# A two-layer hybrid decoder step: the feed-forward norm's scale moves behind the first matrix, and the matrix in front of each norm finishes bank by bank

## The chip, the cores and the metric

The kernel runs on one core of a Trainium2 chip. The metric is the device time of one execution in microseconds (us), the median of three runs. Engines: PE is TensorE's matmul, PEld its weight load, DVE is VectorE, ACT is ScalarE, POOL is GpSimd, SP issues the weight transfers.

## What is computed

Two layers over 288 token columns (256 of a new sequence, 8 x 4 of running ones). In each layer a half-step SwiGLU feed-forward, a token mixing (SSD branch and dilated attention, merged and multiplied by `w_o`), and a second half-step feed-forward, each behind an RMS norm:

```python
def rmsnorm(x, g):
    xf = x.astype(jnp.float32)
    y = xf * lax.rsqrt(jnp.mean(xf * xf, axis=-1, keepdims=True) + NORM_EPS)
    return (y * g.astype(jnp.float32)).astype(x.dtype)

def swiglu(x, w13, w2):
    a, b = jnp.split(x @ w13, 2, axis=-1)
    return (jax.nn.silu(a) * b) @ w2

    x = x + FFN_RES * swiglu(rmsnorm(x, f1n), f1w13, f1w2)
    mix, ... = token_mixing(rmsnorm(x, mn), ...)      # ends in merged @ w_o
    x = x + mix
    x = x + FFN_RES * swiglu(rmsnorm(x, f2n), f2w13, f2w2)
```

The width is 1024 (8 tiles of 128 rows), the inner width of a feed-forward 2816 (22 tiles), all in float32. The root mean square is one number for each token column, so it can be divided out before or after a product with `w13`.

## The kernel before

Activations stand feature by token: `x` is 128 partitions x 8 tiles x 288 columns. Each product of float32 numbers is made of three matmuls on a rounded high part and a low remainder: high weight by high input, high weight by low input, low weight by high input (`product`, lines 1415 to 1417, 128x128 by 128x288).

Weights come in **units** of 128 x 2048 numbers (1 MB), two to a **pair**, slot 0 and slot 1. Each slot has one buffer for the raw weights (`w_raw`), the high part (`w_hi`) and the low part (`w_lo`). The life of a unit: SP loads `w_raw` as soon as the unit before it in the slot has its `w_lo`; ACT copies it to `w_hi` (`high_unit`, line 672) once the load has landed and PE is through with the slot's unit before (`unit_done`); DVE, or POOL in the token mixing, subtracts to `w_lo` (`low_unit`, line 923 or 1336); PE waits for `lo_ready` and uses it in 48 matmuls. There is no second `w_hi` or `w_lo` in a slot, so a unit's preparation starts when the unit before it in its slot is used up.

A feed-forward is 11 pairs of `w13` (`panels`: slot 0 makes 256 columns of the gate half in output banks 0 and 1, slot 1 the same of the other half in banks 2 and 3; ACT takes the first with Silu, DVE multiplies the second in and splits the result) and six pairs of `w2` (`rows`: all eight output banks add up over the whole matrix; a unit holds two row tiles, and for each of them all eight banks get their three matmuls). The sixth pair of `w2` is the tail: each of its units has one row tile, so 24 matmuls. After it `add_to_x` adds the eight banks to `x` in four instructions of two tiles (line 985).

A norm stands between two such matrices: ACT squares `x` (line 679), PE adds the squares over partitions with a matrix of ones (line 1500, 16 instructions), ACT takes the root (line 683), DVE the reciprocal (line 954) and multiplies `x` by gain and reciprocal into `full` (line 958, one instruction a tile); part by part (two tiles) ACT rounds to `u_hi` (line 689) and DVE subtracts to `u_lo` (line 950). PE's first unit of the next matrix takes the four parts as they come. Norm 1 is in front of the first feed-forward, norm 2 in front of the token mixing, norm 3 in front of the second feed-forward; the final norm is a separate, plain one. Ahead of norm 1 PE also turns the layer's vectors of gains (line 1516), and DVE copies them (lines 1011 and 1012).

What sets the order: each engine's program is written out by hand and each engine runs its own strictly in order; semaphores tie them. At the end of a feed-forward ACT's program has the `w_hi` of the next matrix's first unit, then the norm; DVE's has the `w_lo` of that unit, then the additions to `x`. In front of norm 3 POOL makes the `w_lo` of the first pair of `w13`.

Of the kernel before, what the change touches and what calls it, by code (L numbers as in the profile page):

```python
# [23 lines left out]
P = 128  # L24
# [159 lines left out]
def trunk(nc, x_prompt, x_sample, cache_kv_w128, cache_kv_w512, cache_kv_w2048, state_conv, state_ssm,  # L184
# [163 lines left out]
    with ExitStack() as ctx:  # L348
# [23 lines left out]
        row_evac = sem("row_evac", ROWS, 4)  # L372

# [289 lines left out]
        def _(act):  # L663
# [49 lines left out]
            with act.Fori(0, DEPTH) as l:  # L713
                m = l * PAIRS

                act.wait_ge(x_first.sem, 4)
                norm(l, 1, R_W2B - ROWS, m)
# [186 lines left out]
                norm(l, 3, R_WO, m + M_W13B)  # L904
# [14 lines left out]
        def _(dve):  # L919
# [61 lines left out]
            def add_to_x(l, m_end, factor):  # L981

                wait(dve, unit_done[1], l, m_end)
                for o in range(0, KD, 2):
                    dve.scalar_tensor_tensor(out=x[:, o:o + 2, :], in0=ps[:, o:o + 2, 0:T], scalar=factor,
                                             in1=x[:, o:o + 2, :], op0=ALU.mult, op1=ALU.add)\
                        .then_inc(row_evac.sem, 1)
# [19 lines left out]
            with dve.Fori(0, DEPTH) as l:  # L1007
# [325 lines left out]
        def _(pool):  # L1333
# [32 lines left out]
            with pool.Fori(0, DEPTH) as l:  # L1366
# [44 lines left out]
        def _(pe):  # L1411
# [23 lines left out]
            def panels(l, m0, e0, n, norm=None):  # L1435

                settle(pe)
                with pe.Fori(0, n) as i:
                    for s in range(2):
                        pe.wait_ge(evac[s].sem, l * EVACS + (e0 + 1 + i))  # L1440
                        panel_unit(s, l * PAIRS + (m0 + i), None if s else norm)
# [14 lines left out]
            def rows(l, m0, n, hi, lo, ready, tail=0, low_banks=None):  # L1456
# [39 lines left out]
            def norm(l, n):  # L1496
                for o in range(4):
                    wait(pe, squared, l, 4 * n - 3 + o)
                    for k in (2 * o, 2 * o + 1):
                        last = pe.matmul(ps[:, 0, 0:T], ones, full[:, k, :], start=(k == 0), stop=(k == KD - 1))  # L1500
# [39 lines left out]
            with pe.Fori(0, DEPTH) as l:  # L1540
                m = l * PAIRS
                norm(l, 1)
# [320 lines left out]
                for n in range(2 * PAIRS_WO):  # L1863
                    wait(pe, merged_ready, l, n + 1)
                    row_unit(n % 2, m + (M_WO + n // 2), 2 * n, 2, mg_hi, mg_lo, n == 0, n == 2 * PAIRS_WO - 1)
                norm(l, 3)
                wait(pe, row_evac, l, R_WO + 4)
# [53 lines left out]
```

## Time and profile before

| | |
|---|---|
| median of three runs | 2479.61 us (2478.8 to 2480.71) |
| span of the profiled execution | 2479.5 us |
| PE busy | 2237.7 us, 90% of the span |
| PEld busy | 2079.1 us, 84% |
| DVE busy | 1291.6 us, 52% |
| ACT busy | 985.0 us, 40% |
| POOL busy | 417.0 us, 17% |
| chain that ended last | PE 72%, DVE 11%, PEld 5%, ACT 4% |

The profiled execution is as long as the median of the runs. The page's part 5 lists the costliest groups of instructions with the idle time ahead of them on their engine; a timeline lists the instructions of a stretch, each with the idle time before it and what ended that.

### The profile page before, as it was taken

The numbers are of one execution on the slowest core, as the hardware profiler recorded it, in microseconds if no ns is written. First come the engines' busy times: TensorE is split into PE (matmuls) and PEld (weight loads), VectorE is DVE, ScalarE is ACT, GpSimd is POOL, SyncE is SP. The second block draws the span as 40 slices with busy tenths as digits, with TensorE's granted clock in tenths as the row PEclk, the third lists the DMA queues.
The fourth block names the chain that finished last, engine by engine and source line by source line (L and its number), as shares of the span: only waits on it lengthen the run. The fifth ranks groups of instructions, "written<-read, shape, count | busy, mean of one in ns | idle before, by whom it ended". The sixth has DMA issues, their size and how long they took to land.

```text
span 2479.5 us, 38482 instructions
## 1 busy us (share of the span) xinstructions
PE 2237.7 (90%) x15036; PEld 2079.1 (84%) x15036; DVE 1291.6 (52%) x1936; ACT 985.0 (40%) x1121; POOL 417.0 (17%) x162
## 2 busy tenths in 40 slices
PE   7999899988898888899989989999798889869996
PEld 5999889976677788799889989898677778869996
DVE  3553546665656472454355453576665663544543
ACT  3552434253333432454255434343432334325532
POOL 2000002211222355200000000121122223640000
PEclk9999989789888889999999999897988889989998
DMA  7444543413433333344444437442233332434441
GB/s 200 160 165 139 177 149 123 132 52 103 123 92 105 96 103 126 124 158 152 155 129 159 160 120 206 137 132 84 84 99 98 105 115 71 150 107 141 162 157 65
DMA packets 258231, 317.05 MB, mean 128 GB/s; under 512 B 9070, under 2 KB 232846, under 8 KB 258010
## 3 DMA queue, kind: packets, MB, share of 16 engines
q1 hardware_dynamic: 249656, 287.92, 36.4%
q0 software_dynamic: 7776, 26.73, 3.6%
q8 instruction: 76, 1.25, 0.2%
q10 hardware_dynamic: 680, 0.80, 0.1%
q14 instruction: 43, 0.35, 0.0%
HBM read 291.44 MB, written 26.33 MB: 128 GB/s over the span
## 4 chain that ended last, share of the span: by engine, by line
PE 72%; DVE 11%; PEld 5%; ACT 4%; issue 3%; POOL 3%; DVEq 1%; DMA 1%; SPq 0%; PEldq 0%; ACTq 0%; POOLq 0%
PE ps L1415 18%; PE ps L1417 17%; PE ps L1416 17%; PE ps L1516 4%; POOL w_lo L1336 3%; PE ps L1836 2%; PE ps L1832 2%; ACT w_hi L672 2%; DVE a_tri L1207 2%; DVE w_lo L923 1%; PE ps L1779 1%; PEld ps L1415 1%; PEld ps L1691 1%; PE ps L1500 1%; PEld ps L1417 1%
## 5 line engine op out<-in xcount | busy, mean ns | idle before, releaser
L1415 PE MATMUL ps<-u_hi,w_hi 128*128 128x288 f32 x2736 | 866.5, 317 | 50.0 <-DVE u_lo L950 39.7
L1416 PE MATMUL ps<-u_lo,w_hi 128*128 128x288 f32 x2736 | 848.3, 310 | 0.0
L1417 PE MATMUL ps<-u_hi,w_lo 128*128 128x288 f32 x2736 | 845.1, 309 | 0.0
L672 ACT ACTIVATE w_hi<-w_raw 128x2048 fp32r<-128x2048 f32 x249 | 476.2, 1912 | 660.7 <-PE ps L1417 634.8
L923 DVE TENSOR_TENSOR w_lo<-w_raw,w_hi 128x2048 fp32r<-128x2048 f32 x172 | 394.3, 2292 | 547.2 <-ACT w_hi L672 547.1
L1415 PEld LDWEIGHTS ps<-u_hi,w_hi 128*128 128x128 f32 x2736 | 554.7, 203 | 57.3 <-issue 53.7
L1416 PEld LDWEIGHTS ps<-u_lo,w_hi 128*128 128x128 f32 x2736 | 555.8, 203 | 0.5
L1417 PEld LDWEIGHTS ps<-u_hi,w_lo 128*128 128x128 f32 x2736 | 554.8, 203 | 0.0
L1336 POOL TENSOR_TENSOR w_lo<-w_raw,w_hi 128x2048 fp32r<-128x2048 f32 x77 | 358.0, 4649 | 626.0 <-ACT w_hi L672 625.8
L1415 PE MATMUL ps<-h_hi,w_hi 128*128 (+1 forms) x704 | 209.2, 297 | 14.6 <-DVE w_lo L923 14.6
L1417 PE MATMUL ps<-h_hi,w_lo 128*128 (+1 forms) x704 | 207.9, 295 | 0.0
L1416 PE MATMUL ps<-h_lo,w_hi 128*128 (+1 forms) x704 | 207.8, 295 | 0.0
L1415 PEld LDWEIGHTS ps<-h_hi,w_hi 128*128 128x128 f32 x704 | 132.8, 189 | 17.4 <-DVE w_lo L923 11.5
L1373 POOL DMA_DIRECT2D out_dram<-kv_p x6 | 4.1, 680 | 850.0 <-DVE kv_s L1085 849.8
L1416 PEld LDWEIGHTS ps<-h_lo,w_hi 128*128 128x128 f32 x704 | 132.9, 189 | 0.0
L1417 PEld LDWEIGHTS ps<-h_hi,w_lo 128*128 128x128 f32 x704 | 132.7, 188 | 0.0
L1271 DVE SCALAR_TENSOR_TENSOR h<-h,e_s,ps 128x128 f32<-128x128 f32 x256 | 69.0, 341 | 113.1 <-PE ps L1836 112.4
L1106 DVE SCALAR_TENSOR_TENSOR acc<-flat,conv_wt,acc 128x312 f32<-128x312 f32 x192 | 104.4, 585 | 7.3
L1415 PE MATMUL ps<-y_hi,w_hi 128*128 128x288 f32 (+1 forms) x256 | 79.3, 310 | 9.7 <-POOL w_lo L1336 9.7
L672 ACT ACT_TABLE_LOAD x45 | 57.7, 1283 | 71.1 <-DMA w_raw<-in_ffn_w_dram 71.1
L1836 PEld LDWEIGHTS ps<-flat,h_t 128*128 128x128 f32 x512 | 60.7, 195 | 24.3 <-ACT h_t L872 12.1
L1416 PE MATMUL ps<-y_lo,w_hi 128*128 128x288 f32 (+1 forms) x256 | 77.9, 304 | 0.0
(270 smaller groups left out, 2803.6 us busy)
## 6 DMA issues: line engine op xcount, KB each, us to landing
w_raw<-in_ffn_w_dram SPq DMA_DIRECT2D x128, 1024.0 KB, 5.0
w_raw<-in_w_in_dram SPq DMA_DIRECT2D x82, 1024.0 KB, 5.3
h<-in_state_ssm_dram SPq DMA_DIRECT2D x32, 512.0 KB, 4.1
out_dram<-h POOLq DMA_DIRECT2D x32, 512.0 KB, 3.8
w_raw<-in_w_ssd_out_dram SPq DMA_DIRECT2D x16, 1024.0 KB, 4.9
kv_in<-in_cache_kv_w_dram SPq DMA_DIRECT2D x32, 256.0 KB, 4.1
w_raw<-in_w_o_dram SPq DMA_DIRECT2D x8, 1024.0 KB, 5.0
w_raw<-in_ffn_w_dram SPq DMA_DIRECT2D x8, 512.0 KB, 3.5
```

The source lines that it names most:

```text
L672: act.activation(w_hi[s][:], raw[s][:], ACT.Copy).then_inc(hi_ready[s].sem, 1)
L923: dve.tensor_tensor(w_lo[s][:], raw[s][:], w_hi[s][:].bitcast(F32), ALU.subtract)\
L1106: last = dve.scalar_tensor_tensor(out=dst, in0=src, scalar=tap, in1=dst, op0=ALU.mult, op1=ALU.add)
L1207: dve.tensor_scalar(a_tri[c][:, h, :], tri, da[:, c, HPG * g + h:HPG * g + h + 1], None, ALU.mult)
L1271: dve.scalar_tensor_tensor(out=h0[tile % 3][:, b, :], in0=h0[tile % 3][:, b, :], scalar=e_s[:, t, TS + b:TS + b + 1], in1=ps[:, 6 + b // 4 ...
L1336: pool.tensor_tensor(w_lo[s][:], raw[s][:], w_hi[s][:].bitcast(F32), ALU.subtract)\
L1415: pe.matmul(out, wh, hi, start=first, stop=False)
L1416: pe.matmul(out, wh, lo, start=False, stop=False)
L1417: return pe.matmul(out, wl, hi, start=False, stop=last)
L1516: return pe.transpose(out, src, square[0:p, 0, 0:p])
L1832: pe.matmul(ps[:, 6 + n, :], xdte_s[:, t * P:(t + 1) * P], b_diag[:, 4 * n:4 * n + 4, :].rearrange("p b n -> p (b n)"), start=True, stop=True)
L1836: last = pe.matmul(ps[:, 3 - 2 * t, 320 + b * NT:320 + (b + 1) * NT], h0_t[:, b, :], fc[:, TP + b * NT:TP + (b + 1) * NT], start=True, sto ...
```

## The change

Three things.

Norms 1 and 3 become **late norms**: `full` is `x` times the gain alone, so ACT and DVE split it without the root, and PE's first unit of `w13` (slot 0) starts on it. After that unit PE adds up the squares (into bank 4), and after those comes slot 1. The reciprocal root `rinv` is multiplied onto the results of `w13`: DVE now empties both halves of each pair (`silu_a` and `hidden`, times `rinv`), ACT's Silu works on `silu_a` in place, and DVE multiplies the two.

The last unit **in front of each norm goes by output bank**: in the tail of `w2` both units are waited for and then each bank gets its six matmuls, bank after bank; the last unit of `w_o` likewise. A new semaphore `row_done` tells after banks 1, 3 and 5, and the additions to `x` wait part by part. Norm 2 keeps its form, and so does the final norm; the matrix in front of both goes by bank.

In front of norm 3 DVE makes the `w_lo` of the first pair of `w13`, in place of POOL, and the additions to `x` stand inside the late norm.

```diff
@@ ACT @@
+            def late_norm(l, n, m):
+                for part in range(4):
+                    tiles = slice(2 * part, 2 * part + 2)
+                    wait(act, normed_part, l, 4 * n - 3 + part)
+                    act.activation(u_hi[:, tiles], full[:, tiles], ACT.Copy).then_inc(u_hi_ready.sem, 1)
+                high_unit(1, m)
+                for part in range(4):
+                    act.wait_ge(u_ready.sem, u_ready.at(l, 4 * n - 3 + part))
+                    act.activation(full[:, tiles], x[:, tiles], ACT.Square).then_inc(squared.sem, 1)
...
             def swiglu(l, m0, e0, n0):
...
-                    act.activation(silu_a[:], ps[:, 0:2, 0:T], ACT.Silu).then_inc(evac[0].sem, 1)
+                    act.wait_ge(evac[0].sem, l * EVACS + (e0 + 2 + i))
+                    act.activation(silu_a[:], silu_a[:], ACT.Silu).then_inc(silu_ready.sem, 1)
...
@@ DVE @@
+            def late_norm(l, n, gain, add=None):
+                for part in range(4):
+                    if add:
+                        add_part(l, *add, part)
+                        dve.drain()
+                    for k in (2 * part, 2 * part + 1):
+                        last = dve.tensor_scalar(full[:, k, :], x[:, k, :], vecs[:, gain + k:gain + k + 1], None, ALU.mult)
+                    last.then_inc(normed_part.sem, 1)
+                    if part:
+                        late_low_part(l, n, part - 1)
+                late_low_part(l, n, 3)
...
                 low_unit(0, l * PAIRS + (m0 + PAIRS_W13 + PAIRS_W2))
-                add_to_x(l, m0 + PAIRS_W13 + PAIRS_W2, 0.5)
+                for part in range(4):
+                    add_part(l, w0, m0 + PAIRS_W13 + PAIRS_W2, 0.5, part)
...
@@ PE @@
                 if tail:
-                    row_unit(0, l * PAIRS + (m0 + n), 4 * n, 1, hi, lo, False, False)
-                    row_unit(1, l * PAIRS + (m0 + n), 4 * n + 1, 1, hi, lo, False, True)
+                    for s in range(2):
+                        pe.wait_ge(lo_ready[s].sem, l * PAIRS + (m0 + n + 2))
+                    for o in range(KD):
+                        for s in range(2):
+                            end = product(ps[:, o, 0:T], s, o * P, hi[:, 4 * n + s, :], lo[:, 4 * n + s, :], False,
+                                          s == 1)
+                            if o == KD - 1:
+                                end.then_inc(unit_done[s].sem, 1)
+                        if o in (1, 3, 5):
+                            end.then_inc(row_done.sem, 1)
...
             def swiglu(l, m0, e0, u, h):
-                panels(l, m0, e0, PAIRS_W13, (l, u))
+                pe.wait_ge(evac[0].sem, l * EVACS + (e0 + 1))
+                panel_unit(0, l * PAIRS + m0, (l, u))
+                norm(l, u, 4)
+                pe.wait_ge(evac[1].sem, l * EVACS + (e0 + 1))
+                panel_unit(1, l * PAIRS + m0)
+                panels(l, m0, e0, PAIRS_W13, 1)
```

Three places in the engines' programs, before and after. First DVE at the end of the first feed-forward, from the last `w_lo` on; `w_lo_53` is slot 0's, here of the next matrix's first unit. Before:

```order
L923 TENSOR_TENSOR w_lo_53<-w_raw_49,w_hi_51 128x2048 [waits hi_ready0]
L985 SCALAR_TENSOR_TENSOR x<-ps,x 128x576 [waits unit_done1]
L985 SCALAR_TENSOR_TENSOR x<-ps,x 128x576 x3
L484 REGISTER_ALU
L954 RECIPROCAL rinv<-rms 128x288 [waits rms_ready]
```

And in the change:

```order
L939 TENSOR_TENSOR w_lo_53<-w_raw_49,w_hi_51 128x2048 [waits hi_ready0]
L485 ISA
L1035 SCALAR_TENSOR_TENSOR x<-ps,x 128x576 [waits row_done]
L485 REGISTER_ALU
L1035 SCALAR_TENSOR_TENSOR x<-ps,x 128x576 [waits row_done]
L485 REGISTER_ALU
L1035 SCALAR_TENSOR_TENSOR x<-ps,x 128x576 [waits row_done]
L1035 SCALAR_TENSOR_TENSOR x<-ps,x 128x576 [waits unit_done1]
```

The four additions now wait for their banks one by one; the subtraction ahead of them has kept its place.

Second, DVE in front of norm 3, behind the split of the merged branches. Before:

```order
L985 SCALAR_TENSOR_TENSOR x<-ps,x 128x576 [waits unit_done1]
L985 SCALAR_TENSOR_TENSOR x<-ps,x 128x576 x3
L484 REGISTER_ALU
L954 RECIPROCAL rinv<-rms 128x288 [waits rms_ready]
L958 SCALAR_TENSOR_TENSOR full<-x,vecs,rinv 128x288 x4
L484 REGISTER_ALU
L950 TENSOR_TENSOR u_lo<-full,u_hi 128x576 [waits u_hi_ready]
```

And in the change:

```order
L939 TENSOR_TENSOR w_lo_53<-w_raw_49,w_hi_51 128x2048 [waits hi_ready0]
L1035 SCALAR_TENSOR_TENSOR x<-ps,x 128x576 [waits row_done]
L995 TENSOR_SCALAR full<-x,vecs 128x288 x2
L1035 SCALAR_TENSOR_TENSOR x<-ps,x 128x576 [waits row_done]
L995 TENSOR_SCALAR full<-x,vecs 128x288 x2
L485 REGISTER_ALU
L985 TENSOR_TENSOR u_lo<-full,u_hi 128x576 [waits u_hi_ready]
L1035 SCALAR_TENSOR_TENSOR x<-ps,x 128x576 [waits row_done]
```

Additions, gain and split alternate part by part, behind slot 0's subtraction, which POOL had; the wait for the root is gone from here.

Third, ACT around norm 3, up to the first unit inside the loop over pairs of `w13`. Before:

```order
L679 ACTIVATE full<-x 128x576 [waits row_evac]
L681 ACT_TABLE_LOAD
L681 ACTIVATE warm<-eps 128x1
L484 REGISTER_ALU
L683 ACTIVATE rms<-ps,eps 128x288 [waits sum_ready]
L672 ACTIVATE w_hi_52<-w_raw_50 128x2048 [waits unit_done1,raw_in1]
L689 ACTIVATE u_hi<-full 128x576 [waits normed_part] x4
```

And in the change:

```order
L698 ACTIVATE u_hi<-full 128x576 [waits normed_part] x4
L673 ACTIVATE w_hi_52<-w_raw_50 128x2048 [waits unit_done1,raw_in1]
L703 ACTIVATE full<-x 128x576 [waits u_ready] x4
L704 ACT_TABLE_LOAD
L704 ACTIVATE warm<-eps 128x1
L485 REGISTER_ALU
L706 ACTIVATE rms<-ps,eps 128x288 [waits sum_ready]
L716 UNCONDITIONAL_BRANCH
L716 ISA
L672 REGISTER_ALU [waits raw_in0]
L673 ACT_TABLE_LOAD
L673 ACTIVATE w_hi_51<-w_raw_49 128x2048 [waits unit_done0]
```

The rounding to `u_hi` comes first, the squares and the root behind it, and the root is the last step ahead of the loop's first `w_hi`.

## Rows read from the trace of the kernel before

**Rows 1.** The page, parts 1 and 5: busy time; idle before, with its releaser.
```profile
PE 2237.7 (90%) x15036; PEld 2079.1 (84%) x15036; DVE 1291.6 (52%) x1936; ACT 985.0 (40%) x1121; POOL 417.0 (17%) x162
...
L1415 PE MATMUL ps<-u_hi,w_hi 128*128 128x288 f32 x2736 | 866.5, 317 | 50.0 <-DVE u_lo L950 39.7
```

**Rows 2.** Timeline, norm 2 of layer 0: start us, us, engine, line, operation [idle <-releaser].
```profile
251.01 1.91 ACT L672 ACTIVATE w_hi<-w_raw 128x2048 fp32r<-128x2048 f32 x1 [1.23 <-PE ps L1417]
...
252.16 0.40 PE L1415 MATMUL ps<-h_hi,w_hi 128*128 128x288 f32 x1 [1.19 <-DVE w_lo L923]
...
252.96 2.29 DVE L923 TENSOR_TENSOR w_lo<-w_raw,w_hi 128x2048 fp32r<-128x2048 f32 x1 [0.85 <-ACT w_hi L672]
...
255.63 2.75 DVE L985 SCALAR_TENSOR_TENSOR x<-ps,x 128x576 f32<-128x576 f32 x4 [0.38 <-PE ps L1417]
...
257.16 4.15 PE L1500 MATMUL ps<-full,square 128*128 128x288 f32 x16 [1.57 <-ACT full L679]
...
266.53 0.58 PE L1415 MATMUL ps<-u_hi,w_hi 128*128 128x288 f32 x1 [5.23 <-DVE u_lo L950]
```

**Rows 3.** Timeline, between layers, norm 1 of layer 1.
```profile
1235.51 1.91 ACT L672 ACTIVATE w_hi<-w_raw 128x2048 fp32r<-128x2048 f32 x1 [6.19 <-DMA w_raw<-in_ffn_w_dram]
1239.02 1.28 ACT L679 ACT_TABLE_LOAD   x1 [1.60 <-issue]
...
1239.65 2.74 DVE L985 SCALAR_TENSOR_TENSOR x<-ps,x 128x576 f32<-128x576 f32 x4
...
1241.18 5.90 PE L1500 MATMUL ps<-full,square 128*128 128x288 f32 x16 [6.05 <-ACT full L679]
...
1247.30 0.29 DVE L1011 COPY conv_wt<-ps 128x128 f32<-128x128 f32 x1 [4.90 <-PE ps L1516]
...
1252.58 0.58 PE L1415 MATMUL ps<-u_hi,w_hi 128*128 128x288 f32 x1 [5.32 <-DVE u_lo L950]
```

**Rows 4.** Timeline, the final norm's sums.
```profile
2455.34 6.37 PE L1493 MATMUL ps<-full,square 128*128 128x288 f32 x16 [5.09 <-ACT full L908]
```

**Rows 5.** Timeline, norm 3 of layer 0 and the first pair behind it.
```profile
995.45 1.92 ACT L672 ACTIVATE w_hi<-w_raw 128x2048 fp32r<-128x2048 f32 x1 [4.97 <-PE ps L1417]
...
1010.02 4.50 POOL L1336 TENSOR_TENSOR w_lo<-w_raw,w_hi 128x2048 fp32r<-128x2048 f32 x1 [7.98 <-ACT w_hi L672]
...
1010.22 5.90 DVE L958 SCALAR_TENSOR_TENSOR full<-x,vecs,rinv 128x288 f32<-128x288 f32 x4
...
1016.93 0.58 PE L1415 MATMUL ps<-u_hi,w_hi 128*128 128x288 f32 x1 [9.32 <-DVE u_lo L950]
...
1026.31 1.92 ACT L672 ACTIVATE w_hi<-w_raw 128x2048 fp32r<-128x2048 f32 x1 [5.12 <-PE ps L1417]
1028.25 1.28 ACT L697 ACT_TABLE_LOAD   x1
1029.54 0.65 ACT L697 ACTIVATE silu_a<-ps 128x576 f32<-128x576 f32 x1
```

**Rows 6.** Windows behind norm 3: us, PE, PEld, DVE, ACT, POOL busy, granted clock, DMA.
```profile
1016.93:1022.60 5.67, 5.67 (x23) 5.60 (x24) 3.67 (x7) 2.66 (x3) 0.00 (x0) 0.50 0.44 153
1026.35:1032.75 6.40, 6.40 (x50) 6.40 (x49) 2.29 (x1) 3.82 (x3) 0.00 (x0) 1.00 0.08 21
```

**Rows 7.** One line's instructions, two lines of DVE: duration ns min/median/max, start of first and last.
```profile
L950 DVE TENSOR_TENSOR u_lo<-full,u_hi x24: 743/748/759, 36.5 to 2235.0; 128x576 fp32r<-128x576 f32 x24
...
L1207 DVE TENSOR_SCALAR a_tri<-square,da x128: 267/275/5398, 564.2 to 2035.3; 128x128 f32<-128x128 f32 x128
```

**Rows 8.** Timeline, norm 1 of layer 0, at the start of the program.
```profile
26.05 5.89 PE L1500 MATMUL ps<-full,square 128*128 128x288 f32 x16
...
27.73 0.54 DVE L1004 TENSOR_TENSOR lines<-ps,line_mask 4x384 f32<-4x384 f32 x1
...
34.82 1.81 DVE L958 SCALAR_TENSOR_TENSOR full<-x,vecs,rinv 128x288 f32<-128x288 f32 x4
...
37.44 0.58 PE L1415 MATMUL ps<-u_hi,w_hi 128*128 128x288 f32 x1 [5.31 <-DVE u_lo L950]
```

More of the change, by code:

```diff
@@ L689, in norm @@
                     act.activation(u_hi[:, tiles], full[:, tiles], ACT.Copy).then_inc(u_hi_ready.sem, 1)
+            def late_norm(l, n, m):
[5 more added lines that the diff above has]
+                for part in range(4):
+                    tiles = slice(2 * part, 2 * part + 2)
+                    act.wait_ge(u_ready.sem, u_ready.at(l, 4 * n - 3 + part))
+                    act.activation(full[:, tiles], x[:, tiles], ACT.Square).then_inc(squared.sem, 1)
+                act.activation(warm[:], eps[:], ACT.Sqrt)
+                wait(act, sum_ready, l, n)
+                act.activation(rms[:], ps[:, 4, 0:T], ACT.Sqrt, bias=eps[:], scale=1.0 / D)\
+                    .then_inc(rms_ready.sem, 1)
             def swiglu(l, m0, e0, n0):
@@ L978, in swiglu, with add_part @@
                 low_unit(0, l * PAIRS + (m0 + PAIRS_W13 + PAIRS_W2))
-                add_to_x(l, m0 + PAIRS_W13 + PAIRS_W2, 0.5)
[L981 to L987, printed above, removed]
+                for part in range(4):
+                    add_part(l, w0, m0 + PAIRS_W13 + PAIRS_W2, 0.5, part)
+            def add_part(l, w0, m_end, factor, part):
+                o = 2 * part
+                if part < 3:
+                    wait(dve, row_done, l, w0 + part + 1)
+                else:
+                    wait(dve, unit_done[1], l, m_end)
+                dve.scalar_tensor_tensor(out=x[:, o:o + 2, :], in0=ps[:, o:o + 2, 0:T], scalar=factor,
+                                         in1=x[:, o:o + 2, :], op0=ALU.mult, op1=ALU.add)\
+                    .then_inc(row_evac.sem, 1)
             dve.memset(eps[:], EPS)
@@ L1433, in panel_unit, with panels @@
                 last.then_inc(unit_done[s].sem, 1)
[L1435 removed]
+            def panels(l, m0, e0, n, first=0):
                 settle(pe)
[L1438 removed]
+                with pe.Fori(first, n) as i:
                     for s in range(2):
                         pe.wait_ge(evac[s].sem, l * EVACS + (e0 + 1 + i))
[L1441 removed]
+                        panel_unit(s, l * PAIRS + (m0 + i))
             def row_unit(s, m, k0, kt, hi, lo, first, last, k_reg=None):
@@ L1494, in column_sums, with norm @@
                 return last
-            def norm(l, n):
+            def norm(l, n, bank=0):
                 for o in range(4):
@@ L1499, in norm @@
                     for k in (2 * o, 2 * o + 1):
-                        last = pe.matmul(ps[:, 0, 0:T], ones, full[:, k, :], start=(k == 0), stop=(k == KD - 1))
+                        last = pe.matmul(ps[:, bank, 0:T], ones, full[:, k, :], start=(k == 0), stop=(k == KD - 1))
                 last.then_inc(sum_ready.sem, 1)
             def swiglu(l, m0, e0, u, h):
-                panels(l, m0, e0, PAIRS_W13, (l, u))
+                pe.wait_ge(evac[0].sem, l * EVACS + (e0 + 1))
[4 more added lines that the diff above has]
+                panels(l, m0, e0, PAIRS_W13, 1)
                 def low_banks():
@@ L1864, in _ @@
                     wait(pe, merged_ready, l, n + 1)
-                    row_unit(n % 2, m + (M_WO + n // 2), 2 * n, 2, mg_hi, mg_lo, n == 0, n == 2 * PAIRS_WO - 1)
-                norm(l, 3)
-                wait(pe, row_evac, l, R_WO + 4)
+                    if n < 2 * PAIRS_WO - 1:
+                        row_unit(n % 2, m + (M_WO + n // 2), 2 * n, 2, mg_hi, mg_lo, n == 0, False)
+                pe.wait_ge(lo_ready[1].sem, m + (M_WO + PAIRS_WO + 1))
+                for o in range(KD):
+                    for k in range(2):
+                        end = product(ps[:, o, 0:T], 1, k * D + o * P, mg_hi[:, KD - 2 + k, :], mg_lo[:, KD - 2 + k, :],
+                                      False, k == 1)
+                    if o in (1, 3, 5):
+                        end.then_inc(row_done.sem, 1)
+                end.then_inc(unit_done[1].sem, 1)
                 swiglu(l, M_W13B, E_W13B, 3, 2 * PAIRS_W13)
```

47 lines of the change are left out of this document (31 added, 16 removed).

## The prediction

> **What bounds the kernel now.** I read the page's shares first. PE is busy nine tenths of the span, and the one group of its instructions with a large idle time is the first matmul behind a norm: of 50.0 us in front of line 1415, 39.7 us wait for `u_lo` [rows 1]. There are six norms inside the layers, so some 6.6 us each. DVE, ACT and POOL have room, and work of theirs costs time only where PE stands still. So I went to the timelines of the six norms and of the final one, and asked at each which engine ends last.
>
> At norm 2 PE ends the tail at 255.6, the additions run 255.63 to 258.38, the sums 257.16 to 261.31, root, reciprocal, gain and split follow, and PE starts again at 266.53 [rows 2]. At norm 3 the way is longer: four gain instructions that take 1.81 us at the start of the program [rows 8] take 5.90 us, while POOL's `w_lo` runs from 1010.02 to 1014.52 [rows 5]. That is 4.1 us in which one of them stood still. PE restarts at 1016.93 at granted clock 0.50 (1.2 GHz), holds that for 23 matmuls in 5.67 us and comes back to 1.00 (2.4 GHz) [rows 6]; its first unit takes 9.4 us to 1026.31 [rows 5] where a warm one takes 6.40 us [rows 6]. Between the layers the additions did not start with PE's end (1241.18 less 6.05, so 1235.1) but at 1239.65: ACT's `w_hi` of the next matrix's first unit had come late, at 1235.51, for its transfer, and DVE's `w_lo` of it stands ahead of the additions [rows 3]. This row decides most of what follows.
>
> **The change, part by part.** The sum is made against the span of the profiled execution, 2479.5 us, which is as good as the median (2479.61 us). A unit's 48 matmuls count 6.4 us at full clock [rows 6], half a unit 3.2 us, a subtraction to `w_lo` 2.29 us, a copy to `w_hi` 1.91 us, the four additions 2.75 us [rows 2].
>
> *Tail of w2, four times.* By bank, both units of the tail have to be ready before the first product. Before, slot 0's half ran while slot 1's `w_lo` was made, and slot 1's half started at 252.16, after a wait of 1.19 us for it [rows 2]. Now all 48 matmuls start there and end near 258.8, 3.2 us later than before. Only then is slot 0 used up: `unit_done` of both slots comes with the last bank. Before, it came half a tail earlier, and ACT made the next `w_hi` at 251.01 and DVE the next `w_lo` at 252.96, all under PE's second half [rows 2]. That cover is gone. ACT's copy runs 258.8 to 260.7, DVE's subtraction to 263.1, and the additions stand behind it in DVE's program, as the order shows. Their banks have been ready for up to 5 us, and this gains nothing: they start at 263.1 in place of 255.63, **7.5 us later**. ACT's squares stand behind the same copy, so no way leads round it.
>
> At norm 2 all that follows is as before, with one difference: PE has then stood idle for some 5.9 us before the sums, not 1.57 us. The row with such an idle time is the one between layers: 6.05 us, and its sums took 5.90 us in place of 4.15 us [rows 3, 2]. So 1.75 us more, and 7.5 + 1.7 = 9.2 us at each of two norms 2, **+18.4 us** (ends: 7.5, if the sums keep their pace, and 9.5). The restart behind it is at half clock before and after. The final norm has sums of 6.37 us already [rows 4], so its delay is the plain **+7.5 us** (7.0 to 8.5).
>
> *Norm 3, twice.* The last unit of `w_o` has all its conditions as before: 995.5 to 1001.9, and slot 0 was already used up at 995.45 [rows 5], so here `w_hi` and `w_lo` of the next unit are early (997.4, then 999.7, now on DVE, which waits for nothing there). DVE then goes through four parts. Each is an addition (0.69 us, a quarter of 2.75, at best), a drain, two gains and an `u_lo` of 0.75 us [rows 7]. The gain is now an instruction with one tensor; the nearest row is 0.275 us for 128 columns [rows 7], the old form takes 0.45 us for 288 [rows 8]; I take 0.35. With waits and drains about 2.45 us a part. The `u_lo` of the four parts come near 1004.0, 1006.4, 1008.9 and 1009.7. PE starts at 1004, not 1016.93, but is fed in drops, six matmuls every 2.45 us, so I expect its clock to fall as it does in every other wait of such length here, and the second half of the unit to begin slow: the unit ends near 1016. Then come the sums, which were ahead of the unit and now lie between its two slots: 4.15 us at full clock [rows 2]; squares are long done (1013.4). Slot 1 starts near 1020.1, against 1026.3: **6.2 us less, twice, -12.4 us**. With a clock that stays up the unit ends near 1013.7 and the gain is 8.5 us; at 3 us per part and half clock throughout it is 4 us.
>
> *Norm 1 at the start.* The sums, 26.05 to 31.94 [rows 8], leave the front; PE turns the gain vectors at once, DVE is free at 28.27 [rows 8], copies them, and the gains begin near 28.9 in place of 34.82. From there to PE's start it was 2.62 us [rows 8] and is 2.4 now. PE starts at 31.3, 6.1 us earlier, and gives 4.15 us back to the sums: **-2.0 us** (-2.5 to 0, if the next weights' transfers don't follow).
>
> *Norm 1 between layers.* PE ends at 1235.1 + 3.2 = 1238.3, copy and subtraction end at 1242.6, the additions at 1245.4. PE turns the vectors behind the last addition, 1246.1. DVE goes round to the top of the layer's loop, for which ACT's row shows 1.60 us of issue [rows 3]: 1247.1, against 1247.30 before. Behind the copies there is no reciprocal any more, so PE starts near 1250.2, 2.4 us earlier than 1252.58 [rows 3], and owes 4.15 us of sums: **+1.7 us** (-0.5 to +3).
>
> *The pairs of w13.* DVE gets two more instructions per pair, some 0.75 us each, as `u_lo` has [rows 7], on top of 6.6 us in the 12.8 us that PE needs for a pair. ACT's Silu reads SBUF instead of the output banks. Both banks are free long before PE comes back to them, and the subtractions to `w_lo`, which PE does wait for, still follow ACT's copies at once: 0, hidden by PE's matmuls. At the first pair there is less room. Slot 0's next `w_lo` comes 0.54 (root) + 1.28 (table) + 1.92 + 2.29 us and some hand-overs behind the sums, about 6.1 us, and PE's slot 1 covers 6.4 us. I count 0; each us of overrun costs 1 us at each of four norms.
>
> The Trainium skill ("ScalarE: Activation LUTs", section "What ACT_TABLE_LOAD costs") gives a switch of tables 1283 ns and a drain of about 1380 ns more. Here `w_hi` ends at 1028.23, the load begins at 1028.25 and lasts 1.28 us, and Silu begins at 1029.54 [rows 5]: no drain shows. With the page's price, as an estimate, the first pair's way would be 7.5 us and the kernel 4.4 us slower still, near the fourth rival below.
>
> **Sum.** +18.4 + 7.5 - 12.4 - 2.0 + 1.7 = +13.2 us, so 2492.7, say **2493 us**, 0.5% slower.
>
> **The rivals.**
> 1. *The clock stays up* while PE is fed in drops, and through the longer wait before norm 2's sums. Then -17.0 for norm 3 and +15.0 for norm 2: -17.0 + 15.0 + 7.5 - 2.0 + 1.7 = +5.2, 2485 us. For it: a wait of 1.57 us cost no pace [rows 2]. Against it: 6.05 us did [rows 3].
> 2. *The other side: the additions do follow the banks,* because the next unit's `w_hi` and `w_lo` don't hold them. Then the last addition ends near 259.5 against 258.4, with three of four sums already made, norm 2 comes out even, the final norm loses 1.2 us, and the norm between layers gains some 4.6 us: -12.4 - 2.0 - 4.6 + 1.2 = -17.8, 2462 us. It decides the sign once the wait behind the tail, 4.3 us by my forecast, is under 1 us at each of the four places (13.2 / 4 = 3.3). Against it stand the order of DVE and ACT, and the row at 1239.65, where just this wait happened.
> 3. *DVE is too full in the pairs of w13.* It decides once DVE's round is over 12.8 us; by half a us in 44 pairs it would be +22 us, 2515 us. Against it: 6.6 + 1.5 = 8.1 us of work.
> 4. *The first pair overruns*: ACT's way behind the sums holds one more stop of the length of a table load, 1.28 us [rows 5], so 7.4 us for a cover of 6.4, at four norms: +4 us, 2497 us. Against it: ACT's three rows behind norm 3 follow each other without a gap [rows 5].
>
> **How the numbers follow.** Forecast 0.66, rival 1 0.14, rival 2 0.08, rival 3 0.05, rival 4 0.07. The bounds of the terms together give +2 to +22 us, so 2482 to 2502 us, and this holds rivals 1 and 4 too; outside lie rivals 2 and 3 and some of the rest. About 0.2% (5 us) is what a measurement of this kernel can tell from no change. Slower by more: forecast nearly whole, rivals 3 and 4, half of rival 1, 0.78. Within: the other half of rival 1 and the low end of the forecast, 0.13. Faster: rival 2 and a little, 0.09.
>
> **What would show it.** At the four tails the additions begin some 4.3 us behind PE's last product, with ACT's copy and DVE's `w_lo` between; norm 2's sums run at half clock. In front of norm 3 no gain instruction is over 1 us, PE's wait falls from 9.3 us to about 2 us with short ones between the parts, and slot 1 starts behind the sums. The pairs of `w13` keep 12.8 us. The forecast is wrong if the additions start inside the tail, if PE's first unit behind norm 3 runs at full clock, or if a wait of PE for `w_lo` appears in the pairs.

## The result, and the profile after

The changed kernel takes 2485.18 us (median of 20 runs, 2477.94 to 2493.20), the kernel before in the same comparison 2479.96 us. The ratio is 1.0021, with a 95% interval of 1.0011 to 1.003: 0.2% or 5.2 us slower, where 13.2 us was forecast. The profiled execution has a span of 2487.3 us, 7.8 us over that of before. It is one of the longer runs (2489.49 us), so an account made on it comes out some 4 us above the median. The kernel before ran between 2477.07 and 2483.53 us, apart from one run of 5215.91 us that is left out of the ratio; the changed kernel's runs scatter more than twice as wide.

The page of the changed kernel, parts 1 and 5 (columns as in [rows 1]):

```profile
PE 2238.6 (90%) x15036; PEld 2078.7 (84%) x15036; DVE 1355.0 (54%) x2028; ACT 985.2 (40%) x1121; POOL 396.9 (16%) x158
...
L1468 PE MATMUL ps<-u_hi,w_hi 128*128 128x288 f32 x2736 | 862.6, 315 | 36.7 <-DVE u_lo L985 13.8
...
L1468 PE MATMUL ps<-h_hi,w_hi 128*128 (+1 forms) x704 | 213.5, 303 | 27.8 <-DVE w_lo L939 27.8
```

PE's idle time in front of the first matmul behind a norm fell from 50.0 us [rows 1] to 36.7. In return the wait of `w2`'s matmuls for `w_lo` grew to 27.8 us; on the page of the kernel before it is 14.6:

```profile
L1415 PE MATMUL ps<-h_hi,w_hi 128*128 (+1 forms) x704 | 209.2, 297 | 14.6 <-DVE w_lo L923 14.6
```

**Norm 2 of layer 0**, timeline (start us, us, engine, line, operation, idle before and its releaser), to be laid beside [rows 2]:

```profile
248.81 0.37 PE L1468 MATMUL ps<-h_hi,w_hi 128*128 128x288 f32 x1 [4.48 <-DVE w_lo L939]
256.59 1.91 ACT L673 ACTIVATE w_hi<-w_raw 128x2048 fp32r<-128x2048 f32 x1 [10.25 <-PE ps L1470]
258.53 2.29 DVE L939 TENSOR_TENSOR w_lo<-w_raw,w_hi 128x2048 fp32r<-128x2048 f32 x1 [9.87 <-ACT w_hi L673]
260.74 2.74 DVE L1035 SCALAR_TENSOR_TENSOR x<-ps,x 128x576 f32<-128x576 f32 x4
...
262.26 6.17 PE L1561 MATMUL ps<-full,square 128*128 128x288 f32 x16 [5.32 <-ACT full L680]
...
273.67 0.58 PE L1468 MATMUL ps<-u_hi,w_hi 128*128 128x288 f32 x1 [5.24 <-DVE u_lo L966]
```

This is the chain that was forecast: tail, ACT's copy, DVE's subtraction, additions, and sums that are slow again. Two sizes differ. PE waits 4.48 us ahead of the tail, and the tail itself is slow. Windows over three of the four tails, over PE's first unit behind norm 3 in two pieces, and over norm 2's sums (columns as in [rows 6]):

```profile
248.81:257.00 8.19, 8.13 (x48) 7.90 (x48) 0.00 (x0) 0.41 (x1) 0.00 (x0) 0.79 0.43 131
1226.20:1235.60 9.40, 9.36 (x48) 9.13 (x48) 0.00 (x0) 0.39 (x1) 0.00 (x0) 0.67 0.64 211
2444.72:2454.20 9.48, 9.38 (x48) 9.15 (x48) 0.00 (x0) 0.45 (x1) 0.00 (x0) 0.67 0.01 2
1007.53:1012.50 4.97, 2.93 (x18) 2.46 (x18) 4.67 (x9) 2.18 (x3) 0.00 (x0) 1.00 0.24 82
1012.50:1016.64 4.14, 4.14 (x33) 4.12 (x33) 2.29 (x1) 4.12 (x6) 0.00 (x0) 1.00 0.02 4
262.26:268.43 6.17, 6.17 (x16) 4.26 (x16) 1.22 (x2) 3.42 (x5) 0.00 (x0) 0.67 0.56 169
```

The 48 matmuls of a tail take 8.1 to 9.4 us in place of 6.4. Behind norm 3 it is the other way round: granted clock 1.00 all through, though PE is fed in drops.

**Norm 3 of layer 0**, timeline, to be laid beside [rows 5]:

```profile
1003.90 0.75 DVE L1035 SCALAR_TENSOR_TENSOR x<-ps,x 128x576 f32<-128x576 f32 x1
1004.75 0.65 DVE L995 TENSOR_SCALAR full<-x,vecs 128x288 f32<-128x288 f32 x2
...
1006.73 0.75 DVE L985 TENSOR_TENSOR u_lo<-full,u_hi 128x576 fp32r<-128x576 f32 x1
...
1007.53 0.40 PE L1468 MATMUL ps<-u_hi,w_hi 128*128 128x288 f32 x1 [1.30 <-DVE u_lo L985]
...
1009.61 0.40 PE L1468 MATMUL ps<-u_hi,w_hi 128*128 128x288 f32 x1 [1.01 <-DVE u_lo L985]
...
1011.69 0.40 PE L1468 MATMUL ps<-u_hi,w_hi 128*128 128x288 f32 x1 [1.02 <-DVE u_lo L985]
```

PE's waits are 1.30, 1.01 and 1.02 us, where there was one of 9.32 us [rows 5], and the parts follow each other every 2.08 us.

To see where the time went I lined up ACT's 249 copies to `w_hi` of the two kernels, first with first, and took the difference of their starts. What it gains or loses over a stretch is that stretch's price:

| stretch | forecast, us | in the trace, us |
|---|---|---|
| norm 1 at the start | -2.0 | -3.5 |
| tail and norm 2, layer 0 | +9.2 | +10.6 |
| token mixing, layer 0 | 0 | -2.8 |
| norm 3, layer 0 | -6.2 | -9.9 |
| between the layers | +1.7 | +1.5 |
| tail and norm 2, layer 1 | +9.2 | +10.7 |
| token mixing, layer 1 | 0 | +1.1 |
| norm 3, layer 1 | -6.2 | -10.0 |
| last tail | +7.5 | +10.3 |
| pairs of `w13` and `w2` in between | 0 | 0.0 |
| sum | +13.2 | +8.0 |

### The profile page after: what moved, and what is told of

Its sections match the earlier page's. It is cut to its first block, busy times and chain, and to the rows that moved or that the text cites. A ratio compares the mean times of both kernels' runs of the same rounds, so it can differ in the third digit from the quotient of the medians.

```text
span 2487.3 us, 38502 instructions
## 1 busy us (share of the span) xinstructions
PE 2238.6 (90%) x15036; PEld 2078.7 (84%) x15036; DVE 1355.0 (54%) x2028; ACT 985.2 (40%) x1121; POOL 396.9 (16%) x158
## 4 chain that ended last, share of the span: by engine, by line
PE 72%; DVE 11%; PEld 5%; ACT 4%; issue 3%; POOL 2%; DVEq 2%; DMA 0%; PEldq 0%; SPq 0%; ACTq 0%; POOLq 0%
PE ps L1468 19%; PE ps L1469 18%; PE ps L1470 18%; PE ps L1582 4%; ACT w_hi L673 3%; PE ps L1901 2%; PE ps L1897 2%; POOL w_lo L1389 2%; DVE a_tri L1258 2%; DVE w_lo L939 1%; PE ps L1844 1%; PEld ps L1756 1%; PEld ps L1468 1%; PE ps L1561 1%; PEld ps L1469 1%
## 5 line engine op out<-in xcount | busy, mean ns | idle before, releaser
L1468 PE MATMUL ps<-u_hi,w_hi 128*128 128x288 f32 x2736 | 862.6, 315 | 36.7 <-DVE u_lo L985 13.8
L939 DVE TENSOR_TENSOR w_lo<-w_raw,w_hi 128x2048 fp32r<-128x2048 f32 x176 | 403.4, 2292 | 428.2 <-ACT w_hi L673 428.2
L1389 POOL TENSOR_TENSOR w_lo<-w_raw,w_hi 128x2048 fp32r<-128x2048 f32 x73 | 337.8, 4629 | 599.9 <-ACT w_hi L673 599.8
L1468 PE MATMUL ps<-h_hi,w_hi 128*128 (+1 forms) x704 | 213.5, 303 | 27.8 <-DVE w_lo L939 27.8
L1015 DVE TENSOR_TENSOR hidden<-ps,rinv 128x576 f32<-128x576 f32 x44 | 33.3, 757 | 87.3 <-PE ps L1470 87.3
```

Source lines behind the costliest of these rows:

```text
L939: dve.tensor_tensor(w_lo[s][:], raw[s][:], w_hi[s][:].bitcast(F32), ALU.subtract)\
L1389: pool.tensor_tensor(w_lo[s][:], raw[s][:], w_hi[s][:].bitcast(F32), ALU.subtract)\
L1468: pe.matmul(out, wh, hi, start=first, stop=False)
```

## The experiments

The edits are given in short, in the kernel's names; they are not the full code.

**One part undone: the tail of `w2` as before.**

```diff
-  for s: wait lo_ready[s];  for o in banks: for s: product(bank o, slot s); signal after banks 1, 3, 5
+  row_unit(slot 0);  row_unit(slot 1)            # half by half
   # DVE: all four additions wait for unit_done[1]
```

> The changed kernel with one part undone: the last unit of w2 goes half by half as before, and all four additions wait for its end; the late norms and the last unit of w_o by bank stay. Theory A (the last unit of w2 by bank costs more than reckoned, late norms pay more than reckoned): the shifts read from the changed kernel's trace leave -3.5 at the start, -9.9 and -9.7 at the two norms 3 and some -6 between the layers, so 2480 - 29 = 2451 us, between 2446 and 2456. Theory B (the prediction's own terms were right, and an unseen gain elsewhere offset them): -2.0, -12.4 and -5.8, so 2460 us. Theory C (the late norms pay little and the gain is a matter of the clock's phase): 2470 us or more.

Measured: 2451.75 us, ratio 0.9893 (0.9873 to 0.9914). Theory A's number holds: the tail by bank costs 33 us, and all the rest of the change gains 28 us. Its terms hold in part, and the rest is luck: by the starts of ACT's copies the trace has -9.9 us at each norm 3, but -2.6 at the start for -3.5, -3.0 between the layers for -6, and 4.5 us less in the token mixing of layer 0, for which no theory had a term.

**That part alone, in the kernel before.**

```diff
-  row_unit(slot 0);  row_unit(slot 1)
+  wait both slots;  for o in banks: both slots' products; signal after banks 1, 3, 5
   # DVE: each addition waits for its bank; norms as before
```

> The kernel before with one part of the change alone: the last unit of w2 by output bank, each addition waiting for its bank; all norms as before. Theory A, by the shifts in the changed kernel's trace (+10.6, +11.2 and +9.8 at the two norms 2 and the final norm, some +7.5 to +9 between the layers): 2480 + 40 = 2520 us, between 2514 and 2524. Theory B, by the prediction's own terms (9.2 + 9.2 + 7.5 + 7.5): 2513 us. The second rival of the prediction (the additions follow the banks): below 2480 us.

Measured: 2506.95 us, ratio 1.0112 (1.0092 to 1.0132). Slower by 27 us, so the prediction's second rival is out; but less than either sum. The two norms 2 (+11.7 and +10.7) and the last tail (+9.4) are as in theory A. Between the layers the price is 4.6 us only, not 7.5 to 9: there the additions of the kernel before already stood behind a late `w_hi` and `w_lo` [rows 3], so part of the new delay was there. In the two token mixings, which nobody edited, this profile has 5.5 and 2.3 us less than the one of before.

**The additions ahead of the next unit's halves.** Slot 0 is still used up late.

```diff
-  DVE: low_unit(0, next);  four additions
+  DVE: four additions;  low_unit(0, next)
-  ACT: high_unit(0, next);  squares;  root
+  ACT: squares;  load of the root's table;  high_unit(0, next);  root       # norm 2
```

> The changed kernel with the four additions issued on DVE ahead of the next unit's half w_lo, and, at norm 2, the next unit's copy w_hi on ACT behind the squares instead of ahead of them; the last unit of w2 still goes by bank. Theory A (two costs at each end of w2: PE's wait of 4.48 us and the slow clock behind it, and the next unit's halves that stand ahead of the additions): only the second goes. The first three additions then run beside the tail and the sums begin about 2 us after its end instead of 5.4; -4 to -6 at each norm 2, about -6 at the end, -2 between the layers: 2469 us, between 2463 and 2474. If the halves ahead of the additions are the whole of it: below 2455 us. If they are nothing: 2485 us.

Measured: 2471.27 us (2456.03 to 2478.20), ratio 0.995 (0.9924 to 0.9976), as expected. Timeline of its norm 2, layer 0:

```profile
249.37 0.58 PE L1470 MATMUL ps<-h_hi,w_hi 128*128 128x288 f32 x1 [4.48 <-DVE w_lo L941]
252.63 0.76 DVE L1037 SCALAR_TENSOR_TENSOR x<-ps,x 128x576 f32<-128x576 f32 x1 [3.40 <-PE ps L1472]
...
258.03 4.04 PE L1563 MATMUL ps<-full,square 128*128 128x288 f32 x16
...
263.05 2.29 DVE L941 TENSOR_TENSOR w_lo<-w_raw,w_hi 128x2048 fp32r<-128x2048 f32 x1 [4.06 <-ACT w_hi L673]
265.26 1.95 DVE L972 RECIPROCAL rinv<-rms 128x288 f32<-128x288 f32 x1
```

The additions now follow the banks, and the sums come at once and take 4.04 us. But PE's wait of 4.48 us is still there, and the halves, no longer in front of the additions, stand in front of the reciprocal: `w_lo` at 263.05 holds it up to 265.26. A step that has lost its cover has to be paid for somewhere.

**Slot 0's half first, additions ahead.** The cover comes back.

```diff
-  wait both slots;  for o in banks: both slots' products
+  row_unit(slot 0);  wait slot 1;  for o in banks: slot 1's products; signal after banks 1, 3, 5
-  DVE: low_unit(0, next);  four additions
+  DVE: four additions;  low_unit(0, next)
```

> The changed kernel with slot 0's half of w2's last unit whole and first, as before, and only slot 1's half by bank with its signals; and the four additions ahead of the next unit's half w_lo on DVE. Theory A: PE's wait falls from 4.48 us to about 1.2, the clock does not fall, and the additions run beside the second half: against the kernel with the tail as before (2451 expected) about -3 at each norm 2 and -2 at the two other ends: 2441 us, between 2435 and 2449. If the additions ahead gain nothing because PE's sums run at the slow clock anyway: 2451 us, as with the tail as before.

Measured: 2439.65 us, ratio 0.9845 (0.9828 to 0.9861), 1.6% faster than before. Its norm 2, layer 0:

```profile
248.94 1.91 ACT L673 ACTIVATE w_hi<-w_raw 128x2048 fp32r<-128x2048 f32 x1 [1.23 <-PE ps L1470]
...
250.10 0.40 PE L1468 MATMUL ps<-h_hi,w_hi 128*128 128x288 f32 x1 [1.19 <-DVE w_lo L939]
251.19 3.13 DVE L1035 SCALAR_TENSOR_TENSOR x<-ps,x 128x576 f32<-128x576 f32 x4 [1.15 <-PE ps L1470]
...
253.37 4.04 PE L1558 MATMUL ps<-full,square 128*128 128x288 f32 x16
254.24 2.28 DVE L939 TENSOR_TENSOR w_lo<-w_raw,w_hi 128x2048 fp32r<-128x2048 f32 x1
```

PE waits 1.19 us, the copy `w_hi` lies under slot 1's half as before the change [rows 2], the additions run beside that half, and the sums follow the last product without a gap.

**The same without the additions ahead.** Of the two edits above only the first, the tail's order.

> The changed kernel with one edit: slot 0's half of w2's last unit whole and first, slot 1's half by bank with its signals; DVE's half w_lo of the next unit stays ahead of the additions. Theory A (both the longer wait and the block come from slot 0 being used up late; with its half first, w_hi and w_lo of the next unit lie under slot 1's half again): 2442 us, between 2438 and 2447, at most 5 us over the kernel that has the additions ahead as well (2440). Rival (the order on DVE is a cost of its own): 2455 us.

Measured: 2448.61 us, ratio 0.9863 (0.9849 to 0.9877), 1.6 us outside the expected range. With the two before, this makes a square:

| | `w_lo` ahead of the additions | additions ahead |
|---|---|---|
| both slots by bank | 2485.18 (the change) | 2471.27 |
| slot 0's half first | 2448.61 | 2439.65 |

The wait and the used-up slot are the main cost (32 to 37 us). The additions' place costs 9 us where slot 0 is used up early. Where it is late the difference is 14 us, but there the kernel with the additions ahead also has ACT's copy behind the squares, and its six runs scatter over 22 us. I had expected at most 5; at norm 2 of layer 0 the halves were late in any case, ACT's copy at 249.35 behind its transfer, so `w_lo` at 251.30 still held the additions up to 253.51. The sums behind them, after a wait of 1.89 us, took 5.84 us where they take 4.04 in the kernel above:

```profile
249.35 1.92 ACT L673 ACTIVATE w_hi<-w_raw 128x2048 fp32r<-128x2048 f32 x1 [2.02 <-DMA w_raw<-in_w_in_dram]
...
251.30 2.29 DVE L939 TENSOR_TENSOR w_lo<-w_raw,w_hi 128x2048 fp32r<-128x2048 f32 x1 [1.64 <-ACT w_hi L673]
253.51 2.75 DVE L1035 SCALAR_TENSOR_TENSOR x<-ps,x 128x576 f32<-128x576 f32 x4
...
255.03 5.84 PE L1558 MATMUL ps<-full,square 128*128 128x288 f32 x16 [1.89 <-ACT full L680]
```

**What the clock costs in the tails.**

```diff
+  wait slot 0;  34 products into unused columns of bank 7
   wait slot 1;  for o in banks: both slots' products
```

> The changed kernel with 34 products more in front of each tail of w2, into unused columns of a bank, while PE waits 4.48 us for slot 1's w_lo; they compute nothing that is used. In the changed kernel's trace the tails of 48 products take 8.1, 9.4 and 9.4 us at granted clocks of 0.79, 0.67 and 0.67, where 6.4 us is the full pace. Theory A (the wait slows the clock of the tail): the tails take 6.4 to 6.6 us, so -1.6 to -3 us at each of four, 2475 us, between 2472 and 2478, and runs of this kernel lie closer together than those of the changed kernel (2478 to 2493). Rival (the clock's phase is set elsewhere): 2485 us and the same scatter.

Measured: 2478.40 us, ratio to before 0.9987 (0.9978 to 0.9996), some 7 us less than the changed kernel and 0.4 us outside the expected range. Windows over the same three tails:

```profile
248.25:254.80 6.55, 6.55 (x48) 6.38 (x48) 0.00 (x0) 0.29 (x1) 0.00 (x0) 1.00 0.55 161
1226.02:1232.50 6.48, 6.48 (x48) 6.38 (x48) 0.00 (x0) 0.22 (x1) 0.00 (x0) 1.00 0.97 314
2437.77:2444.20 6.43, 6.43 (x48) 6.38 (x48) 0.00 (x0) 0.18 (x1) 0.00 (x0) 1.00 0.00 0
```

48 matmuls at 1.00 and 6.5 us, so it is PE's idleness in the wait that slows the tail. Part of this is lost again at the two norms 2, whose sums took 7.15 and 7.11 us where the changed kernel's took 6.17 and 6.24. The expected drop in scatter did not show: 2472 to 2483 us is still 10 us wide. Why runs of the kernels by bank differ that much stays open.

**Late norms alone.** The first experiment's kernel, and the last unit of `w_o` as before too.

```diff
-  for o in banks: slot 1's products of w_o's last unit; signal after banks 1, 3, 5
+  row_unit(slot 1)
```

> The kernel with the tail of w2 as before (2452 us), and now the last unit of w_o as before too: norms 1 and 3 late, no output bank signalled alone. In the changed kernel the first addition of norm 3 starts 2.3 us ahead of PE's last product of w_o. Theory A (w_o by bank gives that lead and a short wait of PE, and the clock falls if PE waits longer): 2.3 us of lead and about 2 us of slow clock lost at each of two norms 3, 2460 us, between 2456 and 2464. Rival (the additions' lead is eaten by the parts' own pace, and the late norm gives the whole gain): 2452 us.

Measured: 2459.93 us, ratio 0.9907 (0.9893 to 0.9921). Theory A: `w_o` by bank is worth 8 us, and as that theory has it, part of this is the clock. At norm 3 of layer 0 PE waits longer, and its first unit runs at granted clock 0.68, where that of the first experiment's kernel ran at 1.00 (timeline, then a window over the unit):

```profile
997.67 0.61 PE L1466 MATMUL ps<-u_hi,w_hi 128*128 128x288 f32 x1 [3.67 <-DVE u_lo L984]
```

```profile
997.67:1007.73 10.06, 9.52 (x49) 8.82 (x49) 6.96 (x10) 6.96 (x9) 0.00 (x0) 0.68 0.03 7
```

**Halves by DVE alone, in the kernel before.**

```diff
-  POOL: low_unit of both slots of w13's first pair, second feed-forward
+  DVE: low_unit(0);  additions;  norm 3;  low_unit(1)
```

> The kernel before with nothing changed but who makes the low halves of the first pair of the second w13: DVE instead of POOL, slot 0's ahead of the additions, slot 1's behind the norm. Theory A (part of what was put down to the late norm 3 is the end of POOL's subtraction beside DVE's gains, 5.90 us where four take 1.81): the gains lose 4.1 us at each of two norms 3, so -8 us, 2472 us, between 2470 and 2474. Rival (the gains are slow there for another reason): 2480 us, or a few us more, since DVE gets 2.29 us of work ahead of the additions.

Measured: 2467.25 us, ratio 0.9942 (0.9927 to 0.9956): 13.5 us less, even more than expected; 5.3 us lie at each norm 3, most of the rest in the mixings. Timeline of its norm 3, layer 0:

```profile
1007.84 1.80 DVE L958 SCALAR_TENSOR_TENSOR full<-x,vecs,rinv 128x288 f32<-128x288 f32 x4
```

The gains take 1.80 us in place of 5.90 [rows 5]. Who makes a low half, a detail of the change, moves the kernel by 0.5% without any late norm.

**The counter-test: the changed kernel with POOL's halves.**

```diff
-  DVE: low_unit(0);  late norm 3;  low_unit(1)
+  POOL: low_unit of both slots;  DVE: late norm 3
```

> The changed kernel with one part undone: POOL again makes the low halves of the first pair of the second w13. Theory A' (POOL's subtraction and DVE's two-tensor instructions stop each other): DVE's additions, gains and u_lo of norm 3 stretch by some 4 to 7 us, 2485 + 8 to 14: 2496 us, between 2491 and 2501. Rival (it was the gains' old form alone, with two tensors and a scalar, that POOL's subtraction stops; the new form has one tensor): 2485 to 2488 us.

Measured: 2487.43 us, ratio to before 1.002 (1.0011 to 1.003), the same ratio as the changed kernel. The number lies in the rival's range, but neither theory describes what happened. Norm 3 of layer 0:

```profile
1003.65 0.76 DVE L1035 SCALAR_TENSOR_TENSOR x<-ps,x 128x576 f32<-128x576 f32 x1 [17.78 <-PE ps L1468]
1003.93 4.61 POOL L1387 TENSOR_TENSOR w_lo<-w_raw,w_hi 128x2048 fp32r<-128x2048 f32 x1 [2.28 <-ACT w_hi L673]
1004.51 4.48 DVE L995 TENSOR_SCALAR full<-x,vecs 128x288 f32<-128x288 f32 x2
...
1011.12 0.40 PE L1466 MATMUL ps<-u_hi,w_hi 128*128 128x288 f32 x1 [2.70 <-DVE u_lo L985]
```

The rival's reason is wrong: two gains of the new form, with one tensor, take 4.48 us while POOL subtracts and 0.65 us otherwise. But the stop falls early, while PE still works on `w_o`, and most of it is hidden: PE waits 2.70 us in place of 1.30. The stretch over norm 3 is 2.8 and 3.2 us longer than in the changed kernel, not 4 to 7; what the wait does not explain of it is PE's first unit, which runs at a granted clock of 0.67 at layer 0 in place of 1.00. The medians don't tell the two kernels apart. The Trainium skill ("SBUF — State Buffer", section "SBUF: two separate sides") says that VectorE and GpSimd share a port pair that one of them holds alone for a whole instruction; the stop until POOL's end in this row and in [rows 5] agrees with it. The same section of the Trainium skill counts a VectorE operation only if it has two inputs in SBUF or runs in a mode that takes both ports; whether the gain with one tensor runs in such a mode, no run here shows.

**Everything of the best version (half first, additions ahead) but the late norms,** beside that version once more.

```diff
   # half first, additions ahead, w_o by bank, halves by DVE
-  late norms 1 and 3, scale applied to w13's results
+  norms 1 and 3 as before
```

> The kernel with half first and the additions ahead (2440 us), and all norms as before: the norm is applied to x again, the pairs of w13 as before; the last units by bank, the additions' place and DVE's halves stay. Theory A' (new: of the gain at norm 3, 6.8 us is POOL's subtraction out of the way, 2.7 us the bank order of w_o, and the late norm itself nothing; late norm 1 gives 2.5 us at the start and 3 us between the layers): 2446 us, between 2442 and 2451. Rival (late norm 3 gives 3 us at each of two places once the halves are DVE's, as it takes sums, root and reciprocal off the way to the first unit): 2452 us or more.

> The kernel with slot 0's half first and the additions ahead once more, beside the one that has the same and the norms as before: 2440 us, between 2437 and 2444.

Measured: 2458.07 us, ratio 0.9909 (0.9892 to 0.9926), and 2441.55 us, ratio 0.9842 (0.9827 to 0.9856). The late norms are worth 16.5 us in the best version, against 6 expected by theory A' and 12 or more by its rival, so theory A' is out. The traces place 2.5 us at the start, 1.6 and 3.6 at norm 3, 5.3 between the layers, where the gains no longer wait for sums and root, and leave some 3 us to the rest.

**Norm 3, put together.** The time from ACT's copy at 988.56 us in the kernel before to the sixth copy behind it (1045.57), and the same two copies in each kernel (layer 0 / layer 1):

| halves by DVE | late norm 3 | `w_o` by bank | us |
|---|---|---|---|
| no | no | no | 57.0 / 57.0 |
| yes | no | no | 51.7 / 51.7 |
| yes | yes | no | 50.4 / 50.9 |
| yes | no | yes | 50.7 / 50.7 |
| no | yes | yes | 49.9 / 50.3 |
| yes | yes | yes (the change) | 47.1 / 47.1 |

How far such a time scatters is seen in the kernel with the tail by bank alone, which has none of the three: 56.7 / 55.7.

Each of late norm and bank order gives about 1 us on top of the halves; both give 4.6. What is more than the sum, some 2.5 us, is the clock's. Seven kernels have all three, so there are 14 such places: eleven show 47.1 us, and three, in three kernels, show 49.1 to 49.6. The repeated half-first kernel has one of each kind; first its norm 3 of layer 0, then that of layer 1 (timelines, then windows from PE's first matmul to the sums):

```profile
995.26 0.40 PE L1468 MATMUL ps<-u_hi,w_hi 128*128 128x288 f32 x1 [1.32 <-DVE u_lo L985]
...
997.34 0.61 PE L1468 MATMUL ps<-u_hi,w_hi 128*128 128x288 f32 x1 [1.02 <-DVE u_lo L985]
...
2192.35 0.40 PE L1468 MATMUL ps<-u_hi,w_hi 128*128 128x288 f32 x1 [1.31 <-DVE u_lo L985]
...
2194.43 0.40 PE L1468 MATMUL ps<-u_hi,w_hi 128*128 128x288 f32 x1 [1.03 <-DVE u_lo L985]
```

```profile
995.26:1006.36 11.10, 9.81 (x49) 9.23 (x50) 6.96 (x10) 6.95 (x9) 0.00 (x0) 0.69 0.23 70
2192.35:2201.45 9.10, 7.05 (x49) 6.57 (x50) 6.97 (x10) 6.29 (x9) 0.00 (x0) 1.00 0.13 43
```

The first two waits are alike, yet the clock fell at one place and not at the other, and the unit took 2.0 us more; what decides between them stays open. Where it fell, the three parts of the change come near to adding up. The late norm without the bank order (wait 3.67 us, clock 0.68) always had a slow first unit in the two places of its profile; with both, the waits are short, and the clock mostly stays up.

## Why the prediction was right, and where it was not

*Right.* The mechanism at the tails: slot 0 is used up only with the last bank, ACT's copy and DVE's subtraction lose their cover, the additions start 3.8 us behind the tail (248.81 + 8.13, then 260.74), and norm 2's sums run at a lower clock (0.67, 6.17 us for 4.15). The half-first kernels show it by giving the cover back. Right too are the sign, the pairs of `w13` at no cost, and that the second, third and fourth rivals are out.

*Right by luck* is the price between the layers (+1.5 for +1.7). The tail there took 9.36 us, 3 us over the forecast's 6.4. Against that, DVE came from the additions to its copies in 0.7 us, where 1.6 us were reckoned, and PE's first unit took 8.2 us (1245.55 to 1253.76) where it took 9.3 before:

```profile
1239.36 2.74 DVE L1035 SCALAR_TENSOR_TENSOR x<-ps,x 128x576 f32<-128x576 f32 x4
...
1242.80 0.29 DVE L1061 COPY conv_wt<-ps 128x128 f32<-128x128 f32 x1 [0.70 <-PE ps L1582]
...
1245.55 0.61 PE L1468 MATMUL ps<-u_hi,w_hi 128*128 128x288 f32 x1 [2.78 <-DVE u_lo L985]
...
1253.76 4.04 PE L1561 MATMUL ps<-full,square 128*128 128x288 f32 x16
```

The first rival's total, 2485 us, is met by luck as well: it had the tails and norm 2's sums at full clock, and they were not.

*The step that failed is norm 3, and in it two numbers.* "With waits and drains about 2.45 us a part": the parts come every 2.08 us, 0.75 for the addition, 0.65 for two gains and 0.75 for `u_lo`; the gap of 0.1 us between addition and gains is made up where the others overlap. And "I expect its clock to fall as it does in every other wait of such length here": I had the wait of 9.32 us in mind [rows 5], while the waits now are 1.0 to 1.3 us; the nearer row was the 1.57 us that cost the sums no pace [rows 2]. The clock stayed at 1.00, which the prediction had named as a sign of being wrong. Together 3.7 us at each of two norms. So the first rival was half true: it holds behind norm 3 in this profile, and not at the tails. Even at norm 3 the length of the waits does not settle it: in three of the 14 places with all three parts the clock fell behind waits of this length, and 2.0 to 2.5 us of the 3.7 were gone.

*The tails were undersized.* The sum took the later start (3.2 us) and kept 6.4 us for the 48 matmuls. What I didn't ask is what PE does until then: with both slots wanted first it stands 4.48 us in one piece, where it had 1.19 [rows 2], and the tail behind that runs partly at the lower clock. That is 1.6 to 3 us a tail; the 34 extra products take it away. So +10.6 and +10.7 for 9.2 at norm 2, +10.3 for 7.5 at the end. The same question was asked at norm 3, where it did not apply, and not here, where it did.

The terms then go 13.2 - 7.5 (norm 3) + 5.7 (tails) - 1.5 (start) - 1.7 (mixing) - 0.2 (between the layers) = 8.0 us in this profile, and the median of the runs is 5.2; no profile shows where the shorter runs save the rest.

*The start* gave 3.5 us and not 2.0; PE started at 31.03 us (31.3 forecast), and the rest lies in the pace of its first unit.

*Not in any step:* -2.8 us and +1.1 us in the token mixings, whose instructions are the same. In the kernel before, one unit ran with the clock mostly at its lower level; the same unit of the changed kernel ran at the higher one. The first window, of the kernel before, begins at the unit's third matmul, the second at its fifth:

```profile
356.10:361.24 5.14, 5.14 (x26) 5.14 (x25) 2.17 (x5) 0.45 (x2) 0.43 (x1) 0.55 1.00 352
```

```profile
362.66:365.48 2.82, 2.82 (x25) 2.82 (x23) 2.67 (x6) 0.46 (x2) 1.04 (x2) 1.00 1.00 316
```

Most of the experiments' profiles have less time in the mixing of layer 0 than the profile of before, so part of that is chance in the one profile the forecast was made on. What sets it is not settled.

## What to carry to other kernels

Before an order is turned round so that results come out sooner, write down what the old order used up early: here a weight slot, whose copy and subtraction lay under the second half. Signalling by bank pays where only the last operand's products are put in that order and the reader stands first in its engine's program (2440 us against 2485 for the change as it stood and 2452 with the tail as before). And a saving by starting early depends on what it does to PE's waits: late norm, additions by bank and a free DVE gave 9.9 us together, of which the halves alone gave 5.3, each of the two others about 1 us more, and the clock that stayed up through the shorter waits the rest.

## What the runs showed of the hardware

One subtraction on POOL held up DVE's gain for as long as it ran, whether that gain read two tensors (four took 5.90 us for 1.80) or one (two took 4.48 us for 0.65). Three waits of 1.0 to 1.3 us, with six matmuls between them, left PE's granted clock at 1.00 in eleven of 14 places and were followed by a fall to about 0.7 over the unit in three, so the length of the waits alone does not tell. Waits of 3.67 and 4.48 us were followed by a lower clock (0.68, and 0.67 to 0.79), and unused products in the longer one kept it at 1.00 in the tails, for 7 us less in all.
